# Hybrid decoder layer: roots of the gMLP branch on GpSimd, two squares on ScalarE, a one-scalar clamp on VectorE

## The chip, the cores and the metric

The kernel runs on the 8 NeuronCores of one Trainium2 chip. Each core computes 2048 of the 16384 positions (2 sequences of 8192) of one decoder layer; nothing is exchanged between cores, so the recurrence is started up to 6144 positions earlier on every core. The metric is the device time of the slowest core in microseconds (us). Engines are named as the profile does: PE (TensorE), PEld (its weight loads), DVE (VectorE), ACT (ScalarE), POOL (GpSimd), SP (SyncE).

## What is computed

The layer is a token mixer, a cross-attention into 256 memory tokens and a SwiGLU, each between RMS norms. The change lies in the token mixer, cut here to what matters (from the reference):

```python
def gmlp_group(zu, zv, ln_v_g, ln_v_b, w_s, b_s):
    u = gelu(zu)
    v = layer_norm(gelu(zv), ln_v_g, ln_v_b)
    s = einsum('htp,bnphd->bnthd', tril(w_s), chunks(v)) + b_s
    return u * s

def rglru_group(xr, gr, ...):
    xc = causal_dwconv(xr, conv_w, conv_b)
    r, i = sigmoid(xh @ w_a + b_a), sigmoid(xh @ w_x + b_x)
    log_a = -RG_C * r * softplus(-lam)
    a = exp(log_a)
    mult = sqrt(-expm1(2.0 * log_a))          # sqrt(1 - a*a)
    h = scan(a, mult * (i * xc))              # h[t] = a[t] h[t-1] + b[t]
    return gelu(gr) * h

y = concat(rms_norm(y_g, g_out_gmlp), rms_norm(y_r, g_out_lru)) @ w_out
```

rms_norm and layer_norm multiply by 1/sqrt(mean + 1e-6). These are the roots of this text.

## The kernel before

Every engine has its own program, written out by hand in one function (pe_prog, act_prog, dve_prog, pool_prog, sync_prog). An engine runs its instructions strictly in that order; between engines, and between dependent instructions of one, stand semaphores (`wait_ge`). All compute instructions of ACT come from the helper at L950; those of DVE from TT (L1351), TS (L1355), STT (L1359).

The token mixer goes through 16 tiles of 512 positions, t = 0 to 15; the first 12 (N_PRE) only carry the state of the recurrence forward, the last 4 are the core's own. A pass of the main loop with index t finishes tile t and begins tile t + 1. In it, for the recurrence:

- PE projects tile t + 1 in two halves (`project`, L548), computes the input's mean square (`stat`, L535) and the gates (`gates`, L569: R and I for each half). `busy` (L542) issues matmuls that nobody reads; it waits until ACT has read the statistic of `stat`.
- ACT makes the decay a = exp(...) of tile t (`decay`), copies xr into the convolution's last tap (`conv0`), then `gain` (Ln and Exp: 0.5 sqrt(1 - a*a)), `rstd` of tile t + 2, `cast` of the convolved half for PE, and `tanh` of the gates, half by half.
- DVE scales the projections (`evac`), squares the input of tile t + 2, forms the gated input (`input_gate`), then `clamp` (min(a, CL) * a into the tile tm), `taps` (6 instructions a half), `weigh`, four scans and the state's copy.

Into passes t = 4 to 13 the gMLP branch is woven for the core's own 2048 positions, in 8 blocks of 256. Block j has its first step in pass t = j + 4 (`g1`), the second in j + 5 (`g2`), the third in j + 6 (`g3`):

- first: DVE squares the block's input (`g_square`, at the end of the pass before), PE sums it (`g_stat`, L607) and forms u and v (`g_uv`, L617), ACT takes the root (`g_rstd`) and applies it in the gelus (`g_gelu`).
- second: DVE takes the moments of v (`g_moments`), ACT the root of the variance (`g_vrstd`); DVE centres v (`g_center`) and multiplies the root into the mixing weights (`g_weights`); PE mixes (`g_spatial`, L627 and L629), DVE multiplies by u (`g_prod`), ACT sums the squares (`g_ysq`) and takes their root (`g_yrstd`), DVE applies it (`g_scale`).
- third: PE transposes (L639), ACT copies out (`g_tev`).

A root on ACT is Ln followed by Exp with scale -0.5. ACT holds one table of functions at a time; the compiler places an ACT_TABLE_LOAD where the next function is not in it.

In passes t = 13 to 15 and after, the recurrence's output is gated, normed (`o_ysq`, `o_yrstd`, `o_apply`) and multiplied by w_out (`o_out`, L659; evacuated by ACT's `o_evac`; `o_pstat`, L509, is the statistic of its norm). POOL only issues DMAs in its loop over t = 3 to 15: the input of tile t (`x_tile`), the gMLP blocks (`xg_tile`), weights. Its loop index runs 3 ahead of the main loop.

The attention (from about 640 us) and the SwiGLU are not touched.

## Time and profile before

| | us |
|---|---|
| median of 3 runs | 1324.4 (1322.31 to 1324.96) |
| the profiled execution, its own time | 1329.14 |
| its span on the slowest core (core 3) | 1327.6 |
| spans of the 8 cores | 1317.1 to 1327.6 |
| PE busy | 1158.8 (87%) |
| DVE busy | 750.1 (57%) |
| ACT busy | 749.8 (56%) |
| POOL busy | 48.5 (4%) |

The two dies have nearly the same span (medians 1320.8 and 1321.8) and clock. The shares are means over very different stages: in the SwiGLU PE runs alone, in the token mixer all engines take turns. So they do not tell what bounds the passes that the change touches; the table by stages and the waits in the timelines do. In a row of a timeline the bracket at the end is the time for which the engine had been idle, and what ended that.

### The profile page before, as it was taken

Reading aid. Unit: us, or ns where it says so; the run is one execution under the profiler, and the core shown is the slowest. Engines: PE = TensorE matmul, PEld = TensorE weight load, DVE = VectorE, ACT = ScalarE, POOL = GpSimd, SP = SyncE. Lnnn points to the kernel's source line nnn. Section 1 sums busy time; section 2 is a strip of 40 time slices with the busy share of each in tenths; the row PEclk is TensorE's granted clock in tenths of the full one; section 3 lists DMA queues with packets and bytes.
Section 4 is the critical chain, followed back from the end, with each engine's and each line's share of the span. In section 5 each row is a group of like instructions: output and inputs, shape, how many; then the busy total and the mean of one; then the engine's idle time right before and its main releaser. Section 6 shows DMA issues by size and latency. Waiting matters only on the chain.

```text
span 1327.6 us, 22390 instructions; the slowest of 8 cores (1317.1 to 1327.6 us)
## 1 busy us (share of the span) xinstructions
PE 1158.8 (87%) x8529; PEld 826.6 (62%) x8529; DVE 750.1 (57%) x999; ACT 749.8 (56%) x1115; POOL 48.5 (4%) x80
## 2 busy tenths in 40 slices
PE   3677799989988887768799997979999999999996
PEld 1232344444444434446688886868888888888885
DVE  2779888989999878676555655213131322323131
ACT  3766678888878756876557675323333342423322
POOL 1001000000000000000000101000000000000000
PEclk9778889999999988899999999989999999999998
DMA  9546556325540522259659797951010101101000
GB/s 285 127 81 147 93 105 118 80 48 117 107 96 1 85 43 48 32 120 162 147 103 170 120 173 121 166 88 64 1 64 2 64 1 64 39 27 64 1 33 33
DMA packets 18505, 114.29 MB, mean 86 GB/s; under 512 B 2272, under 2 KB 2656, under 8 KB 11616
## 3 DMA queue, kind: packets, MB, share of 16 engines
q0 software_dynamic: 10944, 62.66, 29.4%
q1 hardware_dynamic: 7456, 50.19, 11.6%
q8 instruction: 70, 1.15, 0.3%
q14 instruction: 35, 0.29, 0.1%
HBM read 133.56 MB, written 33.55 MB: 126 GB/s over the span
## 4 chain that ended last, share of the span: by engine, by line
PE 56%; DVE 15%; ACT 14%; issue 9%; DMA 4%; DVEq 0%; ACTq 0%; SPq 0%; POOLq 0%
ACT mem L950 13%; PE pmem L924 12%; PE pmem L906 10%; PE pmem L909 10%; PE pmem L548 7%; DVE mem L1351 5%; DVE mem L1359 4%; DMA mem<-w_down 3%; PE pmem L542 3%; DVE mem L1436 3%; PE pmem L659 3%; PE pmem L818 2%; PE pmem L617 2%; ACT L950 2%; DVE mem L1355 2%
## 5 line engine op out<-in xcount | busy, mean ns | idle before, releaser
L950 ACT ACTIVATE mem<-pmem 128x512 f32<-128x512 f32 (+7 forms) x258 | 186.9, 745 | 382.6 <-PE pmem L909 194.2
L1359 DVE SCALAR_TENSOR_TENSOR mem<-mem 128x512 f32<-128x512 f32 (+4 forms) x472 | 315.9, 737 | 144.8 <-ACT mem L950 138.0
L950 ACT ACTIVATE mem<-mem 128x512 f32<-128x512 f32 (+7 forms) x342 | 291.7, 892 | 37.5 <-DVE mem L1359 10.2
L950 ACT ACTIVATE mem<-pmem,mem 128x256 f32<-128x256 f32 (+1 forms) x352 | 176.6, 578 | 72.3 <-PE pmem L818 32.0
L1351 DVE TENSOR_TENSOR mem<-mem,pmem 128x512 bf16<-128x512 f32 (+1 forms) x96 | 69.6, 731 | 248.8 <-ACT mem L950 242.2
L1351 DVE TENSOR_TENSOR mem<-mem 128x1024 f32<-128x1024 f32 (+3 forms) x93 | 150.2, 1629 | 84.3 <-ACT mem L950 82.7
L906 PE MATMUL pmem<-mem 128*128 128x256 bf16 x1408 | 182.5, 273 | 0.0
L909 PE MATMUL pmem<-mem 128*128 128x256 bf16 x1408 | 182.5, 273 | 0.0
L548 PE MATMUL pmem<-mem 128*128 128x512 bf16 x640 | 160.7, 409 | 20.2 <-DVE mem L1351 20.2
L924 PE MATMUL pmem<-mem 128*128 128x256 bf16 x1408 | 158.9, 275 | 6.8 <-DMA mem<-w_down 6.8
L924 PEld LDWEIGHTS pmem<-mem 128*128 128x128 bf16 x1408 | 138.9, 99 | 24.3 <-issue 7.0
L950 ACT ACT_TABLE_LOAD x83 | 106.5, 1283 | 77.4 <-PE pmem L569 35.6
L906 PEld LDWEIGHTS pmem<-mem 128*128 128x128 bf16 x1408 | 137.8, 98 | 15.9
L909 PEld LDWEIGHTS pmem<-mem 128*128 128x128 bf16 x1408 | 137.8, 98 | 15.9
L548 PEld LDWEIGHTS pmem<-mem 128*128 128x128 bf16 x640 | 65.8, 104 | 110.0 <-issue 50.3
L542 PE MATMUL pmem<-mem 128*128 128x512 bf16 x472 | 120.3, 411 | 15.7 <-ACT mem L950 15.7
L542 PEld LDWEIGHTS pmem<-mem 128*128 128x128 bf16 x472 | 48.5, 104 | 81.5 <-issue 38.3
L1436 DVE TENSOR_TENSOR_SCAN mem<-mem 128x512 f32<-128x512 f32 x64 | 77.0, 1265 | 2.8 <-DVE mem L1351 2.8
L1351 DVE TENSOR_TENSOR mem<-pmem,mem 128x1024 f32<-128x1024 f32 x40 | 48.9, 1223 | 46.9 <-PE pmem L548 43.3
L659 PE MATMUL pmem<-mem 128*128 128x256 bf16 x512 | 60.7, 280 | 13.3 <-ACT mem L950 7.8
L818 PE MATMUL pmem<-mem 128*128 128x256 bf16 x512 | 59.6, 272 | 14.5 <-ACT mem L950 8.0
L659 PEld LDWEIGHTS pmem<-mem 128*128 128x128 bf16 x512 | 51.0, 101 | 23.3 <-issue 15.9
(79 smaller groups left out, 752.7 us busy)
## 6 DMA issues: line engine op xcount, KB each, us to landing
h1d<-mem POOLq DMA_DIRECT2D x16, 1024.0 KB, 9.0
mem<-h1d SPq DMA_DIRECT2D x16, 1024.0 KB, 4.9
mem<-xs POOLq DMA_DIRECT2D x13, 1024.0 KB, 9.5
outp<-mem SPq DMA_DIRECT2D x16, 512.0 KB, 2.7
mem<-xs SPq DMA_DIRECT2D x6, 1024.0 KB, 20.4
mem<-w_uvg SPq DMA_DIRECT2D x3, 2048.0 KB, 11.9
mem<-w_gate POOLq DMA_DIRECT2D x8, 704.0 KB, 17.1
mem<-w_up POOLq DMA_DIRECT2D x8, 704.0 KB, 16.9
```

The source lines that it names most:

```text
L542: e.matmul(ps[6], lhsT=ones1024, rhs=obig, start=True, stop=True)
L548: ins = e.matmul(halves(p[:, j * NT:(j + 1) * NT]), lhsT=w_[:, k, c * 128:(c + 1) * 128], rhs=chunk(xb[t % 2], k), start=(k == 0), stop=(k ...
L617: ins = e.matmul(p[:, c0:c0 + 512], lhsT=xg[(b // 2) % 2][:, k, (b % 2) * 128:(b % 2 + 1) * 128], rhs=w_[:, k, :], start=(k == 0), stop=(k ...
L659: ins = e.matmul(p[:, jj * NM:(jj + 1) * NM], lhsT=w_out[:, k, oc * 128:(oc + 1) * 128], rhs=r, start=(k == 0), stop=(k == KC - 1))
L818: ins = e.matmul(p[:, jj * NM:(jj + 1) * NM], lhsT=w_o[:, k, oc * 128:(oc + 1) * 128], rhs=oT[:, k, :], start=(k == 0), stop=(k == KC - 1))
L906: e.matmul(b[:, j * 512:j * 512 + NF], lhsT=wgH[hf][:, k, fo:fo + 128], rhs=fxn[t % 2][:, k, :], start=(k == 0), stop=(k == KC - 1))
L909: ins = e.matmul(b[:, j * 512 + NF:j * 512 + 2 * NF], lhsT=wuH[hf][:, k, fo:fo + 128], rhs=fxn[t % 2][:, k, :], start=(k == 0), stop=(k == ...
L924: ins = e.matmul(b[:, jj * NF:(jj + 1) * NF], lhsT=wd[:, k, oc * 128:(oc + 1) * 128], rhs=fact[:, k, :], start=(k == 0), stop=(k == FC - 1))
L950: return e.activation(out=out, in_=in_, func=func, **kw)
L1351: return e.tensor_tensor(out=out, in0=a, in1=b, op=op)
L1359: return e.scalar_tensor_tensor(out=out, in0=a, scalar=s, in1=b, op0=op0, op1=op1)
L1436: e.tensor_tensor_scan(out=tm[:, c, :], data0=thr[t % 2][:, c, :], data1=thi[t % 2][:, c, :], initial=state[:, c:c + 1], op0=ALU.mult, op1 ...
```

## The change

Four things change.

1. The three roots of the gMLP branch leave ACT. POOL makes each by adding 1e-6 and raising to the power -0.5 (`power`: a tensor_scalar and a tensor_tensor on 128x2, a semaphore wait between them). ACT only copies the mean out of PE's bank (`g_mean`), since POOL is given it in the on-chip memory. The factor 1/512 of the third root moves into the scale of `g_ysq`. POOL's loop issues them for pass t - 3, behind that pass's x_tile up to tile 13 and ahead of it from tile 14 on.
2. `g_square` moves from DVE to ACT, behind the second tanh of the pass before.
3. The square of the decay moves to ACT: `decay` ends with a Square of the whole tile into tm, which waits for the scan of the tile before (l_h), since that reads tm.
4. DVE's `clamp` is then a tensor_scalar min of tm with CL, in place.

```diff
+            def power(dst, src, done):
+                powers[0] += 1
+                e.tensor_scalar(out=dst, in0=src, scalar1=EPS, scalar2=None, op0=ALU.add).then_inc(g_pw, 1)
+                e.wait_ge(g_pw, powers[0])
+                e.tensor_tensor(out=dst, in0=dst, in1=mhalf, op=ALU.pow).then_inc(done, 1)
+
+            def g_rstd(j):
+                e.wait_ge(g_sl, j + 1)
+                power(gs[:, 2 * (j % 2):2 * (j % 2) + 2], gs[:, 2 * (j % 2):2 * (j % 2) + 2], g_sr)
+
+            def g_vrstd(j):
+                e.wait_ge(g_bn, 4 * j + 4)
...
+                power(rv, mv.rearrange("p (n two) -> p n two", two=2)[:, :, 1], g_vr)
+
+            def g_yrstd(j):
+                e.wait_ge(g_ys, 2 * j + 2)
...
+                power(yr2, ysum, g_yr)
@@ pool_prog, loop over t
-                x_tile(t)
+                if t < N_PRE + 2:
+                    x_tile(t)
+                j1, j2 = g1(t - 3), g2(t - 3)
+                if j1 is not None:
+                    g_rstd(j1)
+                if j2 is not None:
+                    g_vrstd(j2)
+                if t >= N_PRE + 2:
+                    x_tile(t)
+                if 7 <= t < 13:
+                    xg_tile(t - 5)
+                if j2 is not None:
+                    g_yrstd(j2)
@@ act_prog, decay
                     A(thr[t % 2][:, c, :], thr[t % 2][:, c, :], AF.Exp, scale=kq, bias=kq).then_inc(l_ea, 1)
+                if t:
+                    e.wait_ge(l_h, t)
+                if t > N_PRE:
+                    e.wait_ge(o_yr, t - N_PRE)
+                e.wait_ge(l_ea, 4 * t + 4)
+                A(flat(tm), flat(thr[t % 2]), AF.Square).then_inc(l_a2, 1)
@@ act_prog
-            def g_rstd(j):
+            def g_mean(j):
                 e.wait_ge(g_st, j + 1)
...
-                scale_by_exp(d, ps[6][:, 0:2], g_sl, j + 1, -0.5).then_inc(g_sr, 1)
+                A(d, ps[6][:, 0:2], AF.Copy).then_inc(g_sl, 1)
@@ act_prog, main loop
                 if j1 is not None:
-                    g_rstd(j1)
-                if j2 is not None:
-                    g_vrstd(j2)
+                    g_mean(j1)
...
                     g_ysq(2 * j2 + 1)
-                    g_yrstd(j2)
                 tanh(t + 1, 0)
...
                 tanh(t + 1, 1)
+                if g1(t + 1) is not None:
+                    g_square(g1(t + 1))
@@ dve_prog
             def clamp(t):
-                e.wait_ge(l_ea, 4 * t + 4)
                 if t:
                     e.wait_ge(l_h, t)
-                if t > N_PRE:
-                    e.wait_ge(o_yr, t - N_PRE)
-                a = flat(thr[t % 2])
-                STT(flat(tm), a, CL, a, ALU.min, ALU.mult).then_inc(l_cl, 1)
+                e.wait_ge(l_a2, t + 1)
+                TS(flat(tm), flat(tm), CL, ALU.min).then_inc(l_cl, 1)
```

In `decay` the squared decay now gets no clamp before it is squared; the minimum is taken of the square. `g_moments` waits for the finished root (g_vr) where it waited for the Ln.

**ACT, passes t = 9 to 10.** Lines are of each kernel; L950 and L987 are the same helper. `mem` is the on-chip memory, `pmem` PE's banks. Before, from the gelus to the next tile's conv0:

```order
L950 ACTIVATE mem<-pmem,mem 128x512 x4
L950 ACTIVATE mem<-mem 128x1024
L950 ACTIVATE mem<-mem 128x512 x2
L950 ACTIVATE mem<-mem 128x2 x2
L950 ACTIVATE mem<-pmem,mem 128x512 x4
L950 ACTIVATE mem<-mem 128x1024
L950 ACTIVATE mem<-pmem,mem 128x512 x4
L950 ACTIVATE mem<-mem 128x512 x4
L950 ACTIVATE mem<-pmem 128x2
L950 ACTIVATE mem<-mem 128x2 x3
L950 ACTIVATE mem<-pmem 128x4x256
L950 ACTIVATE mem<-mem 128x512 x4
```

And in the changed kernel:

```order
L987 ACTIVATE mem<-pmem,mem 128x512 x4
L987 ACTIVATE mem<-mem 128x1024
L987 ACTIVATE mem<-mem 128x512 x2
L987 ACTIVATE mem<-pmem,mem 128x512 x4
L987 ACTIVATE mem<-mem 128x1024
L987 ACTIVATE mem<-pmem,mem 128x512 x4
L987 ACTIVATE mem<-mem 128x2048
L987 ACTIVATE mem<-mem 128x512 x4
L987 ACTIVATE mem<-mem 128x2048
L987 ACTIVATE mem<-pmem 128x2
L987 ACTIVATE mem<-pmem 128x4x256
L987 ACTIVATE mem<-mem 128x512 x4
```

The two roots' instructions between the squares (128x512 x2) and the first tanh are gone, so are three of the four 128x2 behind the decay; the input square stands ahead of the decay (128x512 x4), the decay's square behind it and ahead of conv0.

**DVE, pass t = 10.** Before, from g_weights to the halo copy of the next pass:

```order
L1355 TENSOR_SCALAR mem<-mem 128x512 x2
L1359 SCALAR_TENSOR_TENSOR mem<-mem 128x2048
L1359 SCALAR_TENSOR_TENSOR mem<-mem 128x512 x6
L1351 TENSOR_TENSOR mem<-mem,pmem 128x1024
L1359 SCALAR_TENSOR_TENSOR mem<-mem 128x512 x6
L1351 TENSOR_TENSOR mem<-mem 128x2048
L1436 SCALAR_TENSOR_TENSOR mem<-mem 128x512 x4
L1355 TENSOR_SCALAR mem<-mem 128x4
L1359 SCALAR_TENSOR_TENSOR mem<-mem 128x512 x2
L1351 TENSOR_TENSOR mem<-mem 128x2048
L1389 COPY mem<-mem 128x4x3
```

And in the changed kernel:

```order
L1391 TENSOR_SCALAR mem<-mem 128x512 x2
L1391 TENSOR_SCALAR mem<-mem 128x2048
L1395 SCALAR_TENSOR_TENSOR mem<-mem 128x512 x6
L1387 TENSOR_TENSOR mem<-mem,pmem 128x1024
L1395 SCALAR_TENSOR_TENSOR mem<-mem 128x512 x6
L1387 TENSOR_TENSOR mem<-mem 128x2048
L1469 SCALAR_TENSOR_TENSOR mem<-mem 128x512 x4
L1391 TENSOR_SCALAR mem<-mem 128x4
L1395 SCALAR_TENSOR_TENSOR mem<-mem 128x512 x2
L1425 COPY mem<-mem 128x4x3
```

The clamp is a TENSOR_SCALAR, and the TENSOR_TENSOR ahead of the halo's copy, g_square, is gone.

**POOL, one turn of its loop.** Before there are only DMAs, each waiting for PE:

```order
L430 DMA mem<-xs 128x2048 [waits l_u]
L469 DMA mem<-w_o 128x4096 [waits c_wf]
L419 DMA mem<-xs 128x2x2048 [waits l_xp]
L419 DMA mem<-xs 128x2x2048 [waits l_xp,l_gp]
L452 DMA mem<-w_out 128x8192 [waits l_u]
```

And now, between the transfer of tile t and the next:

```order
L420 DMA mem<-xs 128x2x2048 [waits l_xp]
L428 TENSOR_SCALAR mem<-mem 128x2 [waits g_sl]
L430 TENSOR_TENSOR mem<-mem 128x2 [waits g_pw]
L428 TENSOR_SCALAR mem<-mem 128x2 [waits g_bn,g_ws]
L430 TENSOR_TENSOR mem<-mem 128x2 [waits g_pw]
L456 DMA mem<-xs 128x2048 [waits l_u]
L428 TENSOR_SCALAR mem<-mem 128x2 [waits g_ys,g_yb]
L430 TENSOR_TENSOR mem<-mem 128x2 [waits g_pw]
```

The root of the variance (g_bn) stands behind the one that waits for ACT's copy (g_sl); the third follows the transfer of a gMLP block.

## Rows read from the trace of the kernel before

**Rows 1.** Busy time by stages: each engine's us and instructions, granted clock, DMA.

```profile
core 3: us, PE busy (x) PEld busy (x) DVE busy (x) ACT busy (x) POOL busy (x), PEclk, DMA share, GB/s
0.00:210.20 210.20, 149.51 (x608) 64.49 (x609) 159.47 (x189) 134.24 (x160) 13.71 (x28) 0.86 0.63 143
210.20:454.00 243.80, 222.92 (x1153) 101.78 (x1152) 224.19 (x258) 199.04 (x290) 8.75 (x14) 0.97 0.36 72
```

**Rows 2.** Timeline of ACT, gMLP passes: start, us, instruction, count [idle before].

```profile
203.49 2.42 ACT L950 ACTIVATE mem<-pmem,mem 128x512 f32<-128x512 f32 x4 [2.87 <-PE pmem L569]
...
207.86 2.42 ACT L950 ACTIVATE mem<-pmem,mem 128x512 f32<-128x512 f32 x4 [1.00 <-PE pmem L569]
210.36 1.28 ACT L950 ACT_TABLE_LOAD   x1
...
401.55 1.59 ACT L950 ACTIVATE mem<-mem 128x1024 bf16<-128x1024 f32 x2
...
404.17 1.28 ACT L950 ACT_TABLE_LOAD   x1
...
411.59 2.42 ACT L950 ACTIVATE mem<-pmem,mem 128x512 f32<-128x512 f32 x4 [0.94 <-PE pmem L569]
...
419.58 1.28 ACT L950 ACT_TABLE_LOAD   x1 [2.54 <-PE pmem L607]
...
426.80 3.91 ACT L950 ACTIVATE mem<-mem 128x2048 f32<-128x2048 f32 x2 [1.30 <-DVE mem L1359]
...
435.53 1.59 ACT L950 ACTIVATE mem<-mem 128x1024 bf16<-128x1024 f32 x2
```

**Rows 3.** Groups of DVE by form: count, busy us, mean ns, idle before.

```profile
L1359 DVE SCALAR_TENSOR_TENSOR mem<-mem 128x2048 f32<-128x2048 f32 x32 | 73.2, 2286 | 16.0 <-ACT mem L950 16.0
...
L1355 DVE TENSOR_SCALAR mem<-mem 128x256 bf16<-128x256 f32 x80 | 22.7, 350 | 1.7
...
L1355 DVE TENSOR_SCALAR mem<-mem 128x512 bf16<-128x512 f32 x40 | 16.8, 481 | 0.6 <-ACT mem L950 0.6
...
L1351 DVE TENSOR_TENSOR mem<-mem 128x2048 bf16<-128x2048 bf16 x8 | 9.8, 1221 | 0.0
```

**Rows 4.** Groups of ACT by form, columns as in the group above.

```profile
L950 ACT ACT_TABLE_LOAD x83 | 106.5, 1283 | 77.4 <-PE pmem L569 35.6 <-PE pmem L607 15.6 <-PE pmem L909 13.9
...
L950 ACT ACTIVATE mem<-mem 128x2048 f32<-128x2048 f32 x36 | 68.7, 1909 | 6.9 <-DVE mem L1359 5.4
```

**Rows 5.** Timeline of PE, passes 9 and 10.

```profile
380.74 5.30 PE L548 MATMUL pmem<-mem 128*128 128x512 bf16 x16 [2.24 <-DVE mem L1351]
...
402.88 1.02 PE L569 MATMUL pmem<-mem 128*128 128x512 bf16 x4 [1.33 <-ACT mem L950]
...
410.90 1.02 PE L569 MATMUL pmem<-mem 128*128 128x512 bf16 x4 [0.96 <-ACT mem L950]
...
415.00 3.61 PE L548 MATMUL pmem<-mem 128*128 128x512 bf16 x16 [0.49 <-DVE mem L1351]
```

**Rows 6.** Timeline of POOL, the kernel's first microseconds.

```profile
4.88 0.52 POOL L443 MEMSET mem<- 1x512 bf16 x1
...
5.53 0.29 POOL L445 TENSOR_SCALAR_AFFINE_SELECT mem<-mem 128x128 bf16<-128x128 bf16 x1
```

**Rows 7.** Timeline of ACT, passes 0, 2 and 3.

```profile
59.78 1.28 ACT L950 ACT_TABLE_LOAD   x1 [0.56 <-DVE mem L1359]
...
119.56 1.52 ACT L950 ACTIVATE mem<-mem 128x512 f32<-128x512 f32 x2 [4.83 <-DVE mem L1359]
...
154.88 1.28 ACT L950 ACT_TABLE_LOAD   x1 [0.30 <-DVE mem L1359]
```

**Rows 8.** Timelines of DVE, PE and ACT, passes 13 to 15.

```profile
502.66 8.92 DVE L1359 SCALAR_TENSOR_TENSOR mem<-mem 128x2048 f32<-128x2048 f32 x11 [0.92 <-ACT mem L950]
...
551.53 8.92 DVE L1359 SCALAR_TENSOR_TENSOR mem<-mem 128x2048 f32<-128x2048 f32 x11 [3.55 <-ACT mem L950]
...
561.74 5.70 PE L548 MATMUL pmem<-mem 128*128 128x512 bf16 x16 [0.67 <-DVE mem L1351]
...
590.49 0.60 ACT L950 ACTIVATE mem<-pmem 128x512 f32<-128x512 f32 x1 [0.99 <-PE pmem L509]
```

More of the change, by code:

```diff
@@ L164, in build_program @@
         gst = ar.alloc([64], F32)
+        mhalf = gst[:, 28:30]
         ones512 = ar.alloc([128], BF16)
@@ L231, in build_program @@
         c_vecs, c_tmask, c_wab, c_ms, c_id = sem("c_vecs"), sem("c_tmask"), sem("c_wab"), sem("c_ms"), sem("c_id")
-        c_hb = sem("c_hb")
+        c_hb, l_a2 = sem("c_hb"), sem("l_a2")
         c_wx2, c_fu, c_fv = sem("c_wx2"), sem("c_fu"), sem("c_fv")
@@ L249, in build_program @@
             sem("g_ln"), sem("g_ws"))
-        g_sp, g_y, g_ys, g_yl, g_yr, g_yb, g_tr, g_te = (sem("g_sp"), sem("g_y"), sem("g_ys"), sem("g_yl"), sem("g_yr"),
+        g_sp, g_y, g_ys, g_pw, g_yr, g_yb, g_tr, g_te = (sem("g_sp"), sem("g_y"), sem("g_ys"), sem("g_pw"), sem("g_yr"),
                                                          sem("g_yb"), sem("g_tr"), sem("g_te"))
@@ L420, in x_tile @@
                             in_=xs_d[2 * t:2 * t + 2].rearrange("s p c -> p s c")).then_inc(l_x[t % 2], 16)
+            powers = [0]
+            def power(dst, src, done):
[8 more added lines that the diff above has]
+                e.wait_ge(g_bn, 4 * j + 4)
+                if j:
+                    e.wait_ge(g_ws, 2 * j)
+                power(rv, mv.rearrange("p (n two) -> p n two", two=2)[:, :, 1], g_vr)
+            def g_yrstd(j):
+                e.wait_ge(g_ys, 2 * j + 2)
+                if j:
+                    e.wait_ge(g_yb, 2 * j)
+                power(yr2, ysum, g_yr)
             def h1_add(n):
@@ L436, in pool_prog @@
             e.memset(ones1, 1.0)
+            e.memset(mhalf, -0.5)
             e.memset(obig, 1.0)
@@ L464, in pool_prog @@
                     xg_tile(1)
-                if 7 <= t < 13:
-                    xg_tile(t - 5)
                 if t == 12:
@@ L1020, in k_evac, with g_square @@
                 A(dst, lpair("K", u, 0), AF.Copy).then_inc(k_ev, 1)
+            def g_square(j):
+                e.wait_ge(g_x[j % 2], 16 * (j // 2 + 1))
+                if j:
+                    e.wait_ge(g_st, j)
+                else:
+                    e.wait_ge(k_xn, KC)
+                A(flat(sqg), flat(xg[j % 2]), AF.Square).then_inc(g_sq, 1)
             def g_rowsum():
@@ L1043, in g_gelu @@
                 A(gv[b % 2], p[:, 512:1024], AF.Gelu_apprx_tanh, scale=r).then_inc(g_ge, 1)
-            def g_vrstd(j):
-                e.wait_ge(g_bn, 4 * j + 4)
-                if j:
-                    e.wait_ge(g_ws, 2 * j)
-                scale_by_exp(rv, mv.rearrange("p (n two) -> p n two", two=2)[:, :, 1], g_vl, j + 1, -0.5).then_inc(g_vr, 1)
             def g_ysq(b):
@@ L1055, in g_ysq @@
                 if b % 2 == 0 and b:
-                    e.wait_ge(g_yl, b // 2)
-                A(junk, gu[(b // 2) % 2][:, 512 * (b % 2):512 * (b % 2) + 512], AF.Square, accum_out=ysum[:, b % 2:b % 2 + 1]).then_inc(g_ys, 1)
-            def g_yrstd(j):
-                e.wait_ge(g_ys, 2 * j + 2)
-                if j:
-                    e.wait_ge(g_yb, 2 * j)
-                A(yr2, ysum, AF.Ln, scale=1.0 / 512.0, bias=EPS).then_inc(g_yl, 1)
-                e.wait_ge(g_yl, j + 1)
-                A(yr2, yr2, AF.Exp, scale=-0.5).then_inc(g_yr, 1)
+                    e.wait_ge(g_yr, b // 2)
+                A(junk, gu[(b // 2) % 2][:, 512 * (b % 2):512 * (b % 2) + 512], AF.Square, scale=512.0 ** -0.5, accum_out=ysum[:, b % 2:b % 2 + 1]).then_inc(g_ys, 1)
             def g_tev(j):
@@ L1454, in g_mask @@
                 e.tensor_copy(out=wsr[0], in_=wsf).then_inc(c_wsb, 1)
-            def g_square(j):
-                e.wait_ge(g_x[j % 2], 16 * (j // 2 + 1))
-                if j:
-                    e.wait_ge(g_st, j)
-                else:
-                    e.wait_ge(k_xn, KC)
-                TT(flat(sqg), flat(xg[j % 2]), flat(xg[j % 2]), ALU.mult).then_inc(g_sq, 1)
             def g_moments(b):
@@ L1467, in g_moments @@
                 if b >= 2:
-                    e.wait_ge(g_vl, b // 2)
+                    e.wait_ge(g_vr, b // 2)
                     e.wait_ge(g_ln, b - 1)
@@ L1591, in dve_prog @@
                     g_scale(2 * j2 + 1)
-                if g1(t + 1) is not None:
-                    g_square(t + 1 - 4)
                 if t == 1:
```

## Prediction, made before the changed kernel was run

> **What bounds the kernel now.** I read the busy table by stages first. The change touches only the first 640 us; the stretch that matters most is 210.2 to 454.0 us, where the gMLP work is woven into the recurrent rounds t = 5 to 11 [rows 1]. DVE is busy 224.2 of 243.8 us there, ACT 199.0, and PE, with its filler matmuls, 222.9: DVE is the fullest and two engines are close behind. A round is counted here from the end of ACT's second tanh pass to the next such end. The first of these ends at 210.2 (207.86 and 2.42 us [rows 2]), the eighth at 454.0; read off the same timeline, the seven rounds between last 30.9, 34.6, 34.1, 34.4, 33.7, 36.0 and 40.0 us. Rounds 7 and 8 begin with an evacuation of memory keys and values, round 10 follows the fold of the gate weights on DVE, and 11 takes in the first output gate.
>
> The waits name the bound: in ACT's timeline [rows 2] 2.54 us for PE's statistic before the load at 419.58, 1.30 us for DVE's clamp before the gain at 426.80, 0.94 us for PE before the second tanh pass at 411.59. Without the first two ACT's round would be 29.7 us. DVE's instructions of a plain round come to 32.7 us without a gap, so a plain round is DVE's.
>
> **DVE loses work.** g_square goes: 1.22 us in its group, 1.13 behind a neighbour, in eight rounds. The clamp was a scalar_tensor_tensor of 2048 elements, 2.29 us. Its one-scalar form is not in the trace at that size: the group takes 350 ns for 256 elements and 481 for 512 [rows 3], 0.51 ns an element, and 350 + 1792 x 0.51 gives 1.27 us. The other end is 2.29, no gain. I take 1.27, since the form is that of those rows: -1.0 in all 16 rounds. DVE's plain round becomes 30.5 us.
>
> **ACT gains two large squares and loses loads.** A 2048-element activation within the on-chip memory is 1.91 us [rows 4], 1.85 behind another. It comes 16 times for the decay and 8 times for the gMLP input. Three pairs of 128x2 roots leave, one 128x2 copy of 0.2 comes. The loads matter more. In round 4 both tanh passes (203.49, 207.86) ran behind the gelus without a load of their own, and one load at 210.36 served the decay's Exp and the Ln after it [rows 2]: gelu's table holds tanh, Ln's holds Exp. Later rounds have four loads because yrstd's Ln stands between gelu and tanh (404.17). With it gone two remain, one for gelu and one ahead of the decay: two loads of 1.28 us [rows 4] saved in each of t = 5 to 11, fourteen in all.
>
> The load at 404.17 was followed by its root 1.30 us later, so 18 us of ACT go with the fourteen. The Trainium skill (ScalarE: Activation LUTs, section What ACT_TABLE_LOAD costs) gives 2.66 us for a switch, a drain included; by it 37 us would go, and the two loads that stay would make the round below 2.8 us longer. The trace decides for 1.3.
>
> **The new plain round**, from C, ACT's first cast (401.55 [rows 2]). Cast, two squares, tanh and second cast now take 5.95 us. But PE's first gates start at C + 1.33 (402.88 [rows 5]), and a projection and filler stand before the second gates (410.90), for which PE was only 0.96 us early. So the second gates can move up by about 1.0 us, not by the 3.1 that ACT saves: tanh starts at C + 8.95 and ends at 11.35. Then input square 1.85, load 1.3, decay 2.95 (414.0 to 417.04), decay square 1.85, copy 0.2: 19.5. Transposed evacuation and conv, 3.8: 23.3. Gain, rstd, load and gelus (426.80 to 435.53), 8.7: 32.0. ACT and PE now bound the round at 32.0 where DVE needs 30.5. The wait for PE's statistic is filled by the squares.
>
> **The new wait.** DVE's g_weights needs vrstd, which on POOL stands behind the other root, and that one waits for ACT's copy at C + 19.5. Behind g_weights in DVE's queue stand the clamp, for which ACT's gain waits, then the taps, for which casts and PE's gates wait. Let L be the time from the copy to vrstd: four POOL instructions with a semaphore between them. The clamp ends at 19.5 + L + 0.8 + 1.2, and conv at 23.3, so L is free up to 1.8 us and costs one for one beyond. The trace has no such operation on POOL. From below: a small select takes 0.29 us, and a POOL instruction starts 0.13 us after the one whose semaphore it waits for [rows 6], 1.3 with the 128x2 size a little under the select. From above: four as long as the memset of 0.52, with their hops 2.5, and one DVE instruction of 2.29 if POOL has to wait for it: 4.8. I take 2.2, since DVE stands idle just then; a plain round is 32.4. The yrstd has 4 us until g_scale reads it, hidden. POOL's transfers wait for PE's projections and follow them as before.
>
> The Trainium skill (SBUF — State Buffer, section Who interferes with whom) says that a GpSimd instruction that reads contends with a DVE one with two SBUF inputs, and no row here can show it; by it L would go to the upper end, which is the slow-POOL rival.
>
> The rounds at L = 2: t=5 32.2 (+1.3; its decay and the Ln behind already shared one load), t=6 32.1 (-2.5), t=7 34.1 (0; the key evacuation hides the input square but still waits for PE), t=8 34.1 (-0.3), t=9 32.1 (-1.6), t=10 and 11 together 73.6 (-2.4; the fold on DVE still delays PE). Together -5.5, and L = 2.2 adds 1.2.
>
> **PE's clock.** PE's own instructions of a plain round are 29.5 us (three 16-matmul groups 10.4, two 12s 5.2, gates 1.8, u/v 6.9, statistics 2.1, spatial 2.6, transposes 0.5). It now runs on from the second gates to the filler and then idles about 2 us before the first gates, which are on the bounding chain. After 2.24 us idle 16 matmuls took 5.30 us, after 0.49 us they took 3.61, after 1.33 nothing happened to the gates [rows 5]. One drop on that chain I price at 1.4 us, under the 1.7 of these rows since part falls on filler; none to five times, two taken: +2.8. The stretch gives -1.5.
>
> **Rounds without gMLP pay.** There the decay square lies ahead of conv on ACT, and ACT's rstd releases PE's filler and gates. t=0: the load before the gain waited 0.56 us for the clamp (59.78), and conv now ends 1.85 later: +1.3. t=1 and 2: conv waits longer for DVE than the square lasts (4.83 us at 119.56), and in t=2 the shorter clamp gives -0.6. t=3: the load at 154.88 waited 0.30, now conv ends 1.55 after it: +1.6 [rows 7]. t=4: ACT waits 2.87 us for PE at 203.49, which covers it: 0. Start: +2.3.
> At the end DVE waits for the decay. t=13: the clamp waited 0.92 us for ACT (502.66 [rows 8]); it starts 1.85 later and is 1.0 shorter, and its end and o_apply behind move 0.65. t=14: the same where 3.55 us were waited (551.53), but ACT's Y evacuation and with it PE's o_pstat come 1.85 later, and the gate matmuls at 561.74, which had waited only 0.67 for DVE, start 1.2 later. Last round: the root at 590.49 had 0.99 us of wait, 1.85 - 0.99 is +0.85. End: +2.7. t=12 nets 0.
>
> **Sum**: -1.5 + 2.3 + 2.7 = +3.5 us. The profiled execution took 1329.1 us, so 1332.6 by its measure; it stands 4.7 above the median of 1324.4, and the forecast for the median is 1327.9. A measurement of this kernel tells about 0.2% (2.6 us) from no change.
>
> **Rivals.**
> 1. All warm: L at most 1.8 and no clock drop. The stretch gives -6.8, the sum -1.8: 1322.6. For it: the granted clock is 0.97 there already. Against: PE's idle time is now in one piece. Chance 0.27.
> 2. The old rounds also held waits of DVE for PE behind cold projections, before g_prod; PE now starts its projection without a gap, so these go too, and another 1 us in each of seven rounds: -8, 1316. For it: rounds 6 and 9 were 1 to 2 us longer than DVE's work. Against: rounds 7 and 8 were already ACT's. Chance 0.18.
> 3. Slow POOL: its roots wait for running DVE instructions or are slow themselves, L is 3.5 to 4, 1.5 more in each of seven rounds: +10 to +14, 1336. It decides from L = 1.8. Against: DVE idles there. Chance 0.17.
> The forecast, +0.5 to +7, has 0.38; its upper part holds further clock drops behind PE's waits of 4 us at the start and the end.
>
> **Chances.** Slower by over 0.2%: slow POOL 0.17 and two thirds of the forecast, 0.43 together; within: the rest of it and most of the warm case, 0.33; faster: rival 2 and a piece of rival 1, 0.24. The range, 1318 to 1338, leaves out rival 2's far end and the slowest POOL.
>
> **What would show it.** 69 table loads for 83; DVE's one-scalar minimum near 1.27 us; DVE idle about 2 us ahead of g_weights with POOL as releaser, where L can be read; plain rounds of 32 to 34 us; matmuls behind the first gates at 3.6 or over 5 us for 16; the gain's load of round 3 about 1.6 us later. It fails if plain rounds fall below 31.5 us, or if L exceeds 3.

## The result, and the profile after

The changed kernel takes 1330.99 us (median; 1329.79 to 1332.96) beside 1324.4 for the kernel before (1322.31 to 1325.63): a ratio of 1.0047, interval 1.0037 to 1.0058, or 6.6 us slower. The forecast was 1327.9 with a range of 1318 to 1338. The profiled execution took 1330.99 us with a span of 1329.5 on its slowest core (1329.14 and 1327.6 before). The medians of the two dies are 1324.1 and 1325.4, where before had 1320.8 and 1321.8, so the typical core lost less than the slowest one.

To see where the time went, one mark is taken in every trace: the start of VectorE's first scan (TENSOR_TENSOR_SCAN) of tiles 4, 11 and 15, as the median of the eight cores of one traced execution. A stretch is the difference of two such medians. Between the marks lie the start, the seven gMLP rounds and the end.

| us, median of the cores | to scan of t=4 | t=4 to 11 | t=11 to 15 | from there | whole |
|---|---|---|---|---|---|
| before | 196.5 | 244.4 | 154.1 | 726.6 | 1321.6 |
| changed | 197.1 | 243.8 | 158.0 | 726.6 | 1325.4 |
| difference | +0.6 | -0.7 | +3.9 | 0.0 | +3.9 |
| forecast | +2.3 | -1.5 | +2.7 | 0 | +3.5 |

The loss is at the end, and the rounds, for which the change is made, gain nothing worth the name. The start's mark wanders by about 2 us between kernels with the same code there, and so does the stretch of the rounds (both below), so no difference under 2 us in these two columns is read as an effect.

Busy time by stages, changed kernel, core 5, columns as in [rows 1]:

```profile
0.00:210.40 210.40, 143.39 (x608) 62.62 (x609) 151.94 (x187) 145.19 (x166) 16.80 (x31) 0.89 0.63 143
210.40:454.30 243.90, 226.33 (x1154) 103.68 (x1153) 210.27 (x252) 199.65 (x255) 42.25 (x56) 0.95 0.36 73
```

In the gMLP stretch DVE has 210.3 us of work where it had 224.2, and ACT 199.7 for 199.0: fourteen loads and the small roots pay for the squares. The stretch is as long as before, so 13.9 us of VectorE's work went and none of the time. The groups by form show that each edit did what it says (count, busy us, mean ns, idle before):

```profile
L987 ACT ACTIVATE mem<-mem 128x2048 f32<-128x2048 f32 x52 | 99.4, 1911 | 11.0 <-DVE mem L1391 8.0
L987 ACT ACT_TABLE_LOAD x69 | 88.5, 1283 | 48.4 <-PE pmem L606 24.8 <-PE pmem L946 13.9 <-PE pmem L546 5.6
...
L1391 DVE TENSOR_SCALAR mem<-mem 128x2048 f32<-128x2048 f32 x16 | 19.6, 1223 | 14.8 <-ACT mem L987 14.8
...
L1391 DVE TENSOR_SCALAR mem<-mem 128x512 bf16<-128x512 f32 x40 | 16.8, 480 | 17.9 <-POOL mem L430 17.9
```

The last row is what replaced the work: VectorE's weights, never kept waiting by POOL before, now stand 17.9 us idle behind its power. One plain round, t=6, shows the way. DVE first, then POOL, then ACT (start, us, instruction, count, idle before):

```profile
250.10 1.40 DVE L1395 SCALAR_TENSOR_TENSOR mem<-mem 128x512 bf16<-128x512 f32 x2
253.92 2.02 DVE L1391 TENSOR_SCALAR mem<-mem 128x512 bf16<-128x512 f32 x3 [2.42 <-POOL mem L430]
```

```profile
251.58 0.21 POOL L428 TENSOR_SCALAR mem<-mem 128x2 f32<-128x2 f32 x1 [3.01 <-ACT mem L987]
251.94 0.72 POOL L430 TENSOR_TENSOR mem<-mem 128x2 f32<-128x2 f32 x1
252.74 0.22 POOL L428 TENSOR_SCALAR mem<-mem 128x2 f32<-128x2 f32 x1
253.11 0.71 POOL L430 TENSOR_TENSOR mem<-mem 128x2 f32<-128x2 f32 x1
```

```profile
251.25 1.07 ACT L987 ACTIVATE mem<-pmem 128x2 f32<-128x2 f32 x2
252.21 2.93 ACT L987 ACTIVATE mem<-mem 128x512 f32<-128x512 f32 x4
256.03 3.92 ACT L987 ACTIVATE mem<-mem 128x2048 f32<-128x2048 f32 x2 [0.90 <-DVE mem L1391]
```

ACT's copy (0.16 us, first of the two merged instructions) ends at 251.4. POOL's four instructions run to 253.8, g_weights starts at 253.92: L = 2.5 us. Two weights and the clamp are the row of 2.02, and ACT's gain has waited 0.90 for it. It is a ring: ACT's copy, POOL's roots, DVE's weights and clamp, ACT's gain, and on through DVE's taps, ACT's casts, PE's gates and ACT's tanh back to the copy. That it bounds the round is what the experiments test.

The waits summed over t=5 to 11 (core 5; us in total, times, longest), ACT's and DVE's:

```profile
ACT mem L987 <- PE pmem L606: 26.5, 8, 6.7
ACT mem L987 <- DVE mem L1391: 8.0, 7, 1.9
```

```profile
DVE mem L1391 <- POOL mem L430: 17.9, 7, 4.1
```

L606 are the gate matmuls. ACT waits about 3.2 us for the second gates in each round (0.94 before, [rows 2]), as here ahead of t=6:

```profile
240.88 2.42 ACT L987 ACTIVATE mem<-pmem,mem 128x512 f32<-128x512 f32 x4 [3.18 <-PE pmem L606]
```

What ACT saves ahead of its second tanh pass it waits out there.

At the end, t=14, in ACT, DVE and PE:

```profile
548.79 4.93 ACT L987 ACTIVATE mem<-mem 128x512 f32<-128x512 f32 x5
...
557.66 3.72 ACT L987 ACTIVATE mem<-pmem 128x1024 f32<-128x1024 f32 x4
...
595.06 0.60 ACT L987 ACTIVATE mem<-pmem 128x512 f32<-128x512 f32 x1 [0.81 <-PE pmem L546]
```

```profile
553.82 1.23 DVE L1391 TENSOR_SCALAR mem<-mem 128x2048 f32<-128x2048 f32 x1 [5.41 <-ACT mem L987]
```

```profile
563.29 5.23 PE L585 MATMUL pmem<-mem 128*128 128x512 bf16 x16
...
572.05 8.81 PE L696 MATMUL pmem<-mem 128*128 128x256 bf16 x64 [2.67 <-ACT mem L987]
```

The five activations at 548.79 are the Exps with the decay square (four before). The clamp waits 5.41 us instead of 3.55, and the projection for the output gate (L585) starts at 563.29 for 561.74 [rows 8]; the Exps had begun 0.43 us later than before (548.79 for 548.36), so 1.1 us are added here. The root at 595.06 stood at 590.49.

### The profile page after: what moved, and what is told of

It is laid out like the page before. It is cut to its first block, busy times and chain, and to the rows that moved or that the text cites. A ratio compares the mean times of both kernels' runs of the same rounds, so it can differ in the third digit from the quotient of the medians.

```text
span 1329.5 us, 22440 instructions; the slowest of 8 cores (1319.3 to 1329.5 us)
## 1 busy us (share of the span) xinstructions
PE 1158.1 (87%) x8529; PEld 828.4 (62%) x8529; DVE 724.5 (54%) x991; ACT 767.9 (58%) x1085; POOL 90.8 (7%) x129
## 4 chain that ended last, share of the span: by engine, by line
PE 57%; ACT 16%; DVE 12%; issue 10%; DMA 4%; DVEq 0%; ACTq 0%; SPq 0%; POOLq 0%
ACT mem L987 14%; PE pmem L961 12%; PE pmem L946 10%; PE pmem L943 10%; PE pmem L585 7%; DVE mem L1387 4%; PE pmem L579 4%; DMA mem<-w_down 3%; PE pmem L696 3%; PE pmem L855 2%; DVE mem L1469 2%; DVE mem L1395 2%; DVE mem L1391 2%; ACT L987 2%; PE pmem L546 2%
## 5 line engine op out<-in xcount | busy, mean ns | idle before, releaser
L987 ACT ACTIVATE mem<-pmem 128x512 f32<-128x512 f32 (+7 forms) x258 | 186.2, 745 | 373.2 <-PE pmem L946 194.2
L1395 DVE SCALAR_TENSOR_TENSOR mem<-mem 128x512 f32<-128x512 f32 (+4 forms) x456 | 280.4, 682 | 139.5 <-ACT mem L987 132.4
L987 ACT ACTIVATE mem<-mem 128x512 f32<-128x512 f32 (+7 forms) x326 | 330.4, 1053 | 36.9 <-DMA mem<-xs 9.3
L987 ACT ACTIVATE mem<-pmem,mem 128x256 f32<-128x256 f32 (+1 forms) x352 | 176.3, 577 | 94.9 <-PE pmem L606 42.0
L1387 DVE TENSOR_TENSOR mem<-mem,pmem 128x512 bf16<-128x512 f32 (+1 forms) x96 | 69.5, 730 | 246.2 <-ACT mem L987 244.0
L1387 DVE TENSOR_TENSOR mem<-mem 128x1024 f32<-128x1024 f32 (+3 forms) x85 | 140.3, 1667 | 86.1 <-ACT mem L987 84.4
L585 PE MATMUL pmem<-mem 128*128 128x512 bf16 x640 | 155.9, 400 | 15.7 <-DVE mem L1387 15.7
L961 PEld LDWEIGHTS pmem<-mem 128*128 128x128 bf16 x1408 | 138.3, 98 | 20.8 <-issue 4.2
L943 PEld LDWEIGHTS pmem<-mem 128*128 128x128 bf16 x1408 | 137.8, 98 | 15.9
L946 PEld LDWEIGHTS pmem<-mem 128*128 128x128 bf16 x1408 | 137.8, 98 | 16.0
L579 PE MATMUL pmem<-mem 128*128 128x512 bf16 x472 | 122.3, 416 | 23.5 <-ACT mem L987 23.5
L585 PEld LDWEIGHTS pmem<-mem 128*128 128x128 bf16 x640 | 64.7, 102 | 100.9 <-issue 36.3
L579 PEld LDWEIGHTS pmem<-mem 128*128 128x128 bf16 x472 | 48.9, 105 | 91.1 <-issue 46.5
L1391 DVE TENSOR_SCALAR mem<-mem 128x256 bf16<-128x256 f32 (+3 forms) x150 | 61.3, 466 | 36.1 <-POOL mem L430 17.9
```

The source lines that it names most:

```text
L579: e.matmul(ps[6], lhsT=ones1024, rhs=obig, start=True, stop=True)
L585: ins = e.matmul(halves(p[:, j * NT:(j + 1) * NT]), lhsT=w_[:, k, c * 128:(c + 1) * 128], rhs=chunk(xb[t % 2], k), start=(k == 0), stop=(k ...
L943: e.matmul(b[:, j * 512:j * 512 + NF], lhsT=wgH[hf][:, k, fo:fo + 128], rhs=fxn[t % 2][:, k, :], start=(k == 0), stop=(k == KC - 1))
L946: ins = e.matmul(b[:, j * 512 + NF:j * 512 + 2 * NF], lhsT=wuH[hf][:, k, fo:fo + 128], rhs=fxn[t % 2][:, k, :], start=(k == 0), stop=(k == ...
L961: ins = e.matmul(b[:, jj * NF:(jj + 1) * NF], lhsT=wd[:, k, oc * 128:(oc + 1) * 128], rhs=fact[:, k, :], start=(k == 0), stop=(k == FC - 1))
L987: return e.activation(out=out, in_=in_, func=func, **kw)
```

## The experiments

Each ratio is to the kernel before, run beside it on the same chip. The three stretches are those of the table above. e1 to e4 ran on one chip, e5 to e8 on a second, e9 to e12 on a third, and the stretches are not corrected for that; the median of the kernel before was 1325.18, 1326.97 and 1325.97 us on them.

| kernel | ratio, interval | to t=4 | t=4 to 11 | t=11 to 15 |
|---|---|---|---|---|
| before | | 196.5 | 244.4 | 154.1 |
| changed | 1.0047 [1.0037, 1.0058] | 197.1 | 243.8 | 158.0 |
| e1 without decay part | 0.9979 [0.9969, 0.9988] | 196.1 | 240.7 | 153.5 |
| e2 decay part alone | 1.0062 [1.0048, 1.0076] | 198.2 | 246.7 | 158.4 |
| e3 roots alone | 1.0004 [0.9991, 1.0018] | 196.4 | 243.9 | 153.5 |
| e4 input square alone | 1.0006 [0.9983, 1.0030] | 196.6 | 242.8 | 154.9 |
| e5 changed, g_vrstd first | 1.0003 [0.9994, 1.0012] | 198.6 | 236.5 | 157.9 |
| e6 e1, g_vrstd first | 0.9954 [0.9939, 0.9969] | 197.8 | 236.5 | 154.8 |
| e7 decay part in t=5 to 11 only | 1.0013 [1.0004, 1.0021] | 196.5 | 244.0 | 154.6 |
| e8 changed, one root more on POOL | 1.0113 [1.0098, 1.0129] | 197.3 | 253.5 | 158.2 |
| e9 e6, 12 fillers out | 0.9942 [0.9929, 0.9954] | 195.8 | 233.6 | 154.1 |
| e10 changed, 12 fillers out | 0.9966 [0.9954, 0.9979] | 196.8 | 236.3 | 154.5 |
| e11 e7, g_vrstd first | 0.9963 [0.9948, 0.9978] | 198.0 | 238.4 | 154.5 |
| e12 e11, 12 fillers out | 0.9955 [0.9941, 0.9968] | 195.8 | 237.2 | 153.6 |

e11 and e12 have the same code up to t=4 and differ by 2.1 us there; that is the scatter of the first mark. e5 and e11 have the same code in t=5 to 11 and differ by 1.9 us there (236.5, 238.4).

### The parts by themselves

The theory after the result: the ring with POOL bounds the rounds, and the decay square costs where ACT alone carries the path. Rivals: POOL's wait is the whole loss; PE's clock is.

**e1** undoes the decay part:

```diff
-                A(flat(tm), flat(thr[t % 2]), AF.Square).then_inc(l_a2, 1)
...
-                TS(flat(tm), flat(tm), CL, ALU.min).then_inc(l_cl, 1)
...
+                a = flat(thr[t % 2])
+                STT(flat(tm), a, CL, a, ALU.min, ALU.mult).then_inc(l_cl, 1)
```

> The changed kernel with the decay part undone: the clamp is again one scalar_tensor_tensor of VectorE behind the last Exp, ScalarE has no decay square; roots on GpSimd and the input square on ScalarE stay. Theory (the decay square costs where ScalarE alone carries the path): over the cores' medians the scan of t=11 starts within 1 us of before (440.96) or earlier, the scan of t=15 comes at 595 (before 595.03, changed 598.87), and the run is 3 to 5 us faster than the changed kernel: 1326 us. In the rounds VectorE gets 1.0 us back onto its row, ScalarE loses 1.85: if VectorE with its wait on GpSimd bounds them they are 0.5 to 1.0 us longer each (+3.5 to +7 by t=11), if ScalarE does they are shorter. Rival (slow GpSimd, the whole loss is the new wait): no better than the changed kernel, 1330 to 1333. Rival (TensorE's clock): the rounds' times scatter as the fillers are cold or warm, whatever ScalarE has to do.

Measured: 0.9979, faster than the kernel before. The end is back at 153.5, and the rounds are 3.0 us shorter than the changed kernel's. Without the square ACT reaches its copy 1.85 us sooner, and DVE, with one microsecond more of work in each round, waits only 8.7 us for POOL (core 5, t=5 to 11):

```profile
DVE mem L1384 <- POOL mem L430: 8.7, 6, 2.3
```

```profile
ACT mem L987 <- DVE mem L1388: 18.0, 8, 3.1
```

ACT now waits 18.0 us for the clamp where it waited 8.0. That is the test of who leads. With the decay square the ring starts late, at ACT; without it VectorE leads. The part of the expectation that had the rounds longer by VectorE's microsecond was wrong.

**e2** is the kernel before with those lines the other way round.

> The kernel before with only the decay part: Square of ScalarE behind the Exps, clamp as a one-scalar minimum of VectorE; all roots on ScalarE, input square on VectorE. Theory: the end (t=12 to 15) loses 3.0 us as in the changed kernel; in the seven rounds ScalarE, with its tables untouched, carries 1.85 us more and VectorE 1.0 less, so they are 0.9 to 1.85 us longer: +6 to +13. Sum 1333 to 1340 us. Rival (VectorE bounds the rounds): +3 alone, 1327. Rival (slow GpSimd is the changed kernel's loss): 1325 to 1327.

Measured 1.0062. End +4.3, rounds +2.2 and not the 6 to 13 expected: most of ACT's 1.85 us is covered in the old rounds by its waits. On core 5 its wait for PE's statistic (L607) falls from 12.5 to 6.6 us and that for DVE's clamp from 6.3 to 0.5. No root is on POOL here, so POOL is not the whole loss.

**e3** leaves both squares on VectorE, with the roots on POOL; **e4** is the kernel before with the input square alone:

```diff
-                TT(flat(sqg), flat(xg[j % 2]), flat(xg[j % 2]), ALU.mult).then_inc(g_sq, 1)
+                A(flat(sqg), flat(xg[j % 2]), AF.Square).then_inc(g_sq, 1)
```

> The changed kernel with both squares put back on VectorE: only the roots are on GpSimd. Theory: ScalarE has 14 table loads and 48 small activations fewer, VectorE has its old busy time (32.0 us of a round of 34.8) plus a wait of 2.0 to 2.5 us for GpSimd, so VectorE bounds the rounds at 34 to 34.8: 0 to -5 us by t=11, nothing after. Sum 1320 to 1325 us. Rival (slow GpSimd): VectorE's busy time plus a wait of 3.5 to 4 us, rounds 0.7 to 1.2 longer, 1329 to 1333.

> The kernel before with only the input square on ScalarE, behind the second tanh pass. Theory: of what ScalarE gets (1.85 us at the end of its round, ahead of the next conv and Exps, and in t=3) 0.9 to 1.85 us a round shows, as ScalarE with its table loads leads the round, less what VectorE gains (1.1): 0 to +9 us by t=11; nothing at the end. Sum 1325 to 1333 us. Rival (VectorE bounds the rounds): -1.1 a round, 1316 to 1318.

Measured 1.0004 and 1.0006, neither to be told from no change. The rounds are 0.5 and 1.6 us shorter, within the scatter, and together (e1) 3.7. So e3 gains nothing of its 0 to 5 us for certain, and e4 not the 0 to 9 that its rounds were to lose. The fourteen table loads that e3 saves (69 for 83 there too) buy almost nothing alone. That VectorE with its old work and the new wait bounds e3's rounds is argued, not tested; ACT waits 20.5 us for it there on core 5. The decay part is thus the loser: with the other two it costs 0.0068 of the time (1.0047 less 0.9979), 9 us; alone 0.0062, 8 us.

### The wait for POOL

g_vrstd's input is ready some 7 us before g_weights wants it, but it stands in POOL's queue behind the x tile's DMA, which waits for PE, and behind g_rstd, which waits for ACT's copy. **e5** moves it ahead of both, and nothing else; **e6** does the same to e1:

```diff
+                j1, j2 = g1(t - 3), g2(t - 3)
+                if j2 is not None:
+                    g_vrstd(j2)
                 if t < N_PRE + 2:
                     x_tile(t)
-                j1, j2 = g1(t - 3), g2(t - 3)
                 if j1 is not None:
                     g_rstd(j1)
-                if j2 is not None:
-                    g_vrstd(j2)
```

> The changed kernel with GpSimd's order alone changed: the root of the gate's variance (g_vrstd), whose input is there some 7 us before VectorE wants it, is taken ahead of the x tile's DMA and of the g_rstd that waits for ScalarE's copy. Theory (VectorE's wait for GpSimd, 17.9 us in t=5 to 11, delays the clamp, for which ScalarE waits 8.0 us there): that wait goes nearly to nothing, ScalarE's 0.9 us a round goes, rounds 0.9 us shorter, the scan of t=11 starts at 434 to 437 (changed 440.9), sum 1323 to 1326 us. Rival (TensorE bounds the interval of the second gates, 3.2 us of waiting in each round): the clamp comes sooner, and the second tanh pass waits for TensorE as much longer; within 1.5 us of the changed kernel, 1330.

> Roots on GpSimd with g_vrstd first, input square on ScalarE, decay's square on VectorE as before. Theory: ScalarE waited 18.0 us for the clamp in t=5 to 11 without the decay part, 8.7 us of it VectorE's wait for GpSimd; that part goes, so -8 by t=11 against the run without it (1323): 1314 to 1317 us. Rival (TensorE): no better than 1321.

e5: the rounds take 236.5 us for 243.8, 7.3 less, and the run is level with the kernel before. The row that named POOL is gone and PE's spatial product is the new first entry (core 5, same stretch):

```profile
DVE mem L1387 <- PE pmem L666: 11.1, 7, 2.3
```

```profile
ACT mem L987 <- PE pmem L606: 28.2, 8, 5.5
ACT mem L987 <- DVE mem L1391: 1.3, 1, 1.3
```

ACT's wait for the clamp is 1.3 us for 8.0: the gain in time, 7.3, is about the wait that went, 6.7. The rival that PE would swallow it falls. It is the place behind g_rstd that cost the time: in t=6 of the changed kernel POOL had issued its transfer at 247.81 and then stood idle for 3.01 us, until ACT's copy. e6 is the fastest so far, 0.9954, but from e1 the rounds gain 4.2, not 8: without the decay square VectorE leads, and its own work stays (ACT still waits 12.7 us for the clamp).

**e8** does the opposite, a second unused root ahead of g_vrstd:

```diff
+                spare = gst[:, 30:32]
+                powers[0] += 2
+                e.tensor_scalar(out=spare, in0=mv[:, 0:2], scalar1=1e3, scalar2=None, op0=ALU.add).then_inc(g_pw, 1)
+                e.wait_ge(g_pw, powers[0] - 1)
+                e.tensor_tensor(out=spare, in0=spare, in1=mhalf, op=ALU.pow).then_inc(g_pw, 1)
+                e.wait_ge(g_pw, powers[0])
```

> The changed kernel with a second, unused root (add and power, 128x2) on GpSimd ahead of g_vrstd in each round: VectorE's wait for GpSimd grows by 1.2 us (0.22 + 0.72 and two hops of 0.14) in all eight rounds. Theory: ScalarE already waits 0.9 us for the clamp, so all of it shows: +1.2 x 7 = +8 us by t=11, 1338 to 1340. Rival (TensorE bounds the rounds): +0 to +2.

```profile
DVE mem L1397 <- POOL mem L430: 28.0, 7, 5.3
```

```profile
ACT mem L993 <- DVE mem L1397: 16.1, 7, 3.1
```

VectorE waits 10.1 us more over seven rounds, ACT 8.1 more for the clamp, and the rounds are 9.7 longer (253.5 for 243.8). The price of L is about one for one: 9.7 us for 10.1 more of waiting here, and in e5 7.3 us for the 6.7 that ACT no longer waits.

### The end

**e7** has the decay part in t=5 to 11 alone; **e11** adds g_vrstd first:

```diff
-                if t:
+                if 5 <= t <= 11:
...
```

> The changed kernel with the decay's square on ScalarE in t=5 to 11 alone; in t=0 to 4 and 12 to 15 the clamp is VectorE's scalar_tensor_tensor. Theory (where ScalarE leads, each 1.85 us shows): the rounds as in the changed kernel (scan of t=11 at 440 to 441), t=12 to 15 4.5 us shorter, sum 1326 us. Rival (the square costs only in the rounds, by what ScalarE and GpSimd have to do there): 1330.

> The changed kernel with g_vrstd first and the decay's square on ScalarE in t=5 to 11 alone. Theory: both repairs add up, -5.5 (wait for GpSimd) and -3.5 (end): 1321 to 1323 us, as good as or slightly behind the run with the square on VectorE throughout (1320.5), since in those rounds ScalarE and TensorE lead with it, and VectorE without it. Rival (VectorE is what bounds the rounds once the wait is gone): the square on ScalarE helps there, 1314 to 1318.

e7: rounds as in the changed kernel (244.0), end 154.6 for 158.0, ratio 1.0013. So 3.4 us are what t=12 to 15 pay, where 4.5 were expected. e5 beside e6 has the same difference at the end, 3.2, and none in the rounds: once the wait for POOL is gone, the decay square in t=5 to 11 costs nothing and brings nothing. e11 is level with e6 (0.9963 and 0.9954, the intervals overlap).

### The filler matmuls

In each round PE runs 12 matmuls that nobody reads between the projection and the second gates, for which ACT waits 3.2 us. **e9** (e6), **e10** (changed) and **e12** (e11) leave them out wherever gMLP work is in the pass; that is t=5 to 11 and the pass after, so a little of the effect lies beyond the second mark.

```diff
-                if i is None and t >= 0:
+                if i is None and t >= 0 and j2 is None:
                     busy(12)
```

> Roots on GpSimd with g_vrstd first, input square on ScalarE, decay's square on VectorE, and in t=5 to 11 TensorE's 12 filler matmuls between project and the second gates left out (they write nothing that is read). Theory: ScalarE's wait of 3.2 us for the second gates falls to about 0.4; VectorE with 32 us of work in a round of 33.5 soon leads, so the rounds are 0.5 to 1.5 us shorter: -3 to -10 us by t=11 against the run with the fillers (1320.5), if TensorE's clock holds. Rival (the clock): the stretch's granted clock falls from 0.98 to below 0.92, the gates and the 16 fillers take 5 to 6 us for 3.6, and nothing or less than nothing is left: 1320 to 1330.

> The changed kernel with the same 12 filler matmuls left out in t=5 to 11. It tests that TensorE bounds the interval of the second gates in the changed kernel: theory: ScalarE's 3.2 us wait falls to about 0.4, and as ScalarE (with the loop ScalarE to GpSimd to VectorE to ScalarE) leads the round, 1.5 to 2.7 us of each of seven rounds go: 1312 to 1320 us, if the clock holds. Rival (the clock): granted clock of t=5 to 11 falls from 0.95 to below 0.90, cold gates take back 1.7 us each: 1325 to 1335.

> The kernel of the run before with the 12 fillers left out in t=5 to 11. Theory: VectorE has slack here, ScalarE and TensorE lead, so nearly all of the filler's 2.7 us shows in each of seven rounds: -10 to -18 us, 1303 to 1311. Rival (the clock): nothing, 1320 to 1330, with a granted clock below 0.92 in the stretch.

e10: the rounds lose 7.5 us, 1.1 each where 1.5 to 2.7 were expected, and the changed kernel comes out ahead of before at 0.9966. So the fillers stood on the ring, in the step from PE's gates to ACT's tanh. e9 is the best of all at 0.9942, 7.7 us by the ratio under the kernel before, its interval overlapping e6's; its rounds gain 2.9 us.

e12 missed: -10 to -18 expected, -1.2 measured in the rounds. Two things made it so. The first is another bound. From scan to scan t=6 lasts 31.4 us (median of the cores) in e5, e6, e9, e10, e11 and e12 alike, with fillers and without, where the changed kernel has 32.8. DVE's product for the mixing (g_prod) in t=6 of e5 and then of e12, both core 0:

```profile
254.06 1.22 DVE L1387 TENSOR_TENSOR mem<-mem,pmem 128x1024 f32<-128x1024 f32 x1 [1.05 <-PE pmem L666]
```

```profile
252.55 1.22 DVE L1387 TENSOR_TENSOR mem<-mem,pmem 128x1024 f32<-128x1024 f32 x1 [1.05 <-PE pmem L666]
```

The same wait stands in both. It closes a second ring of PE and DVE alone: projection, u and v, mixing, then DVE's product, taps, scans and the evacuation that frees the bank for the next projection. The 12 fillers do not lie on it. This is why e5 and e10, each with one repair, stop at nearly the same length of the rounds, 236.5 and 236.3 us, and why their gains do not add up. By the scan of t=9 leaving the fillers out had given e12 4.7 us, nearly all of it in t=7 and 8, which e11 passed in 33.9 and 33.8 us.

The second is that 3.6 us of these are paid back by the scan of t=11. PE's rows of e11 and then e12 at the same place, core 3, passes 9 and 10:

```profile
359.74 3.62 PE L585 MATMUL pmem<-mem 128*128 128x512 bf16 x16
...
372.03 5.30 PE L585 MATMUL pmem<-mem 128*128 128x512 bf16 x16 [2.63 <-DVE mem L1387]
...
405.16 3.61 PE L585 MATMUL pmem<-mem 128*128 128x512 bf16 x16 [1.42 <-DVE mem L1387]
```

```profile
355.69 3.62 PE L585 MATMUL pmem<-mem 128*128 128x512 bf16 x16
359.51 1.02 PE L606 MATMUL pmem<-mem 128*128 128x512 bf16 x4 [0.21 <-ACT mem L987]
368.63 6.55 PE L585 MATMUL pmem<-mem 128*128 128x512 bf16 x16 [5.51 <-DVE mem L1387]
...
403.00 6.43 PE L585 MATMUL pmem<-mem 128*128 128x512 bf16 x16 [3.63 <-DVE mem L1387]
```

The second gates are done sooner, PE then idles 5.51 us instead of 2.63 until VectorE has freed the bank, and the projection behind takes 6.55 and 6.43 us where it took 5.30 and 3.61. The granted clock over these four is 0.53 and 0.54 in e12, about the lower of the two levels (1.2 GHz of 2.4), and 0.67 and 1.00 in e11. VectorE's waits for projection and mixing in passes 9 to 11 grow from 7.3 to 12.5 us on this core. All eight cores of e12 have both slow projections. The missing filler alone does not bring them: without it the second takes 3.6 us on five cores of e9 and seven of e10.

## Why the forecast held, and where its steps missed

The forecast of slower by a little held in sign and order of size, and that was in part luck. The price of the new wait was far too low, the start cost next to nothing, the rounds without the wait gained a little more than foreseen, and the errors cancelled. The sum was +3.5 us, the run lost 6.6.

**What the edits cost.** 69 loads, as counted. The load at 245.11 was followed by its Exp 1.30 us later, the price the sum had taken; the Trainium skill's 2.66 us for a switch (ScalarE: Activation LUTs, section What ACT_TABLE_LOAD costs) is not what this trace shows. The one-scalar minimum is 1.223 us for an estimate of 1.27. ACT's new squares are 1.91. The tables were shared as foreseen.

**L, the step that failed.** The forecast had L = 2.2, free up to 1.8, and one for one beyond. That is 2.5 us over the rounds: 1.2 for L = 2.2, and 1.3 inside the -5.5, which holds for L = 2 (with L free the warm rival has -6.8). The mechanism held (e8, e5); the term was mis-sized. L is 2.5, free up to 1.6 (2.5 less ACT's wait of 0.9), and taking the wait away gives 7.3 us, not 2.5. The difference of 0.4 a round was too fine: a small error on each side of it doubles it. The step also overlooked the cheapest remedy, that the root's input had been there for 7 us and only POOL's order kept it waiting.

**What the rounds gain.** Without any wait the forecast's rounds gained 6.8 us; e5 has 244.4 - 236.5 = 7.9. That is 1.1 more, within the scatter, and far from the 13 or 14 that rival 2 wants in the rounds (its -8 is the whole sum, with 5.0 of start and end in it). So where the forecast had -6.8, L +2.5 and the clock +2.8, the runs have -7.9 and +7.3, whatever the clock does being in both: -0.6 for -1.5.

**PE bounds the second gates.** Foreseen: the wait went from 0.94 to 3.2 us, and e10 shows that it lay on the bounding ring: 7.5 us without the fillers. What bounds the plain round once either cause is gone, the ring of PE and DVE with its 31.4 us, the forecast did not have; it put ACT and PE there, at 32.0.

**PE's clock, +2.8.** It was put in the wrong place. The forecast had the drop in front of the first gates, with the 16 matmuls behind at over 5 us; they take 3.62. The slow groups are the filler ahead, as in t=6 of the changed kernel:

```profile
260.58 6.36 PE L579 MATMUL pmem<-mem 128*128 128x512 bf16 x16 [1.38 <-ACT mem L987]
266.77 1.03 PE L606 MATMUL pmem<-mem 128*128 128x512 bf16 x4
267.63 3.62 PE L585 MATMUL pmem<-mem 128*128 128x512 bf16 x16
```

The granted clock over the first row is 0.55, over the last 1.00. Most of the slowness falls on matmuls that nobody reads: here the first gates start 0.9 us after the end of the cast that they read, where 0.3 was enough at 402.88 before, so this round pays some 0.7 us. Between 235 and 430 us the granted clock is 0.95 to 0.98 over the cores (0.97 to 0.99 before), 0.94 to 0.96 in e8 and 0.97 to 0.99 in e5. In these three it is the lower the longer the wait for POOL; but e6, without that wait, has 0.96 to 0.98, so it is not the wait alone. What the clock costs over all seven rounds stays open.

**The start, +2.3.** The single steps came as said: the gain's load of round 0 at 61.08 for 59.78 (+1.3), that of round 3 at 156.93 for 154.88 (+2.05, where 1.6 more was forecast) [rows 7]. But they did not add up: by the scan of t=4 the median shows +0.6, and from the first scan of t=0 to that of t=4 it takes 126.1 us for 126.2. There t=3 got shorter (30.2 us for 32.0) and t=4, put at 0, longer (32.8 for 31.2). Pairs with and without the decay part differ by 0.6 (e7), 1.0 (e1), 0.7 (e5 and e6) and 1.7 us (e2 and before), all within the scatter of 2 us of this mark; what is left of the term stays open, and so does why t=3 is shorter. On the profiled cores the projection ahead of t=4's scan took 3.62 us for 4.38, but two other cores of the kernel before (0 and 5) had 3.62 as well.

**The end, +2.7.** Measured +3.9; by pairs with and without the square 3.2 (e5, e6), 3.4 (changed, e7), 4.3 (e2, before) and 4.5 (changed, e1). The step of t=14 came: 1.1 us by the rows above, for 1.2. The text of the forecast calls the matmuls at 561.74 gate matmuls; they are the projection for the output gate. The last round's term failed: it took 1.85 less the 0.99 us that ACT had waited for PE's statistic. But that statistic hangs on ACT as well and moved along; the wait is still 0.81, and between the tanh passes before it (582.79, 580.04 before) and the root the round grew from 10.45 to 12.27, the whole 1.8. A further share is PE's clock: the 64 output matmuls take 8.81 or 7.15 us, and in the changed kernel all eight cores had 8.81 in t=14, before six of eight.

**The rivals.** Slow POOL named the right place, but its mechanism did not happen where it counts and its 1336 was too high: L is 2.5, not 3.5 to 4. All warm falls, since L is over 1.8. The cores' median of +3.9 is close to the sum of +3.5, while the run, which is timed by its slowest core, stands at +6.6.
